# Dummy matmuls at the start, another split and load order of the gate values, another order of the first head's projections

### What does this kernel compute?

```python
proj = x @ w_in                                   # x: (2, 4096, 2048)
q_a, k_a, v_a, z_a, u_g, v_g, z_g, q_c, z_c, g_logit = jnp.split(proj, split_at, axis=-1)
y_a = _moba_attention(q_a, k_a, v_a) * jax.nn.silu(z_a)
# spatial gate: v normed after gelu, mixed inside chunks of 128 positions
u = jax.nn.gelu(u_g)
v = _layer_norm(jax.nn.gelu(v_g), ln_v_g, ln_v_b)
mixed = jnp.einsum('gts,bcsgd->bctgd', w_causal, vc) + b_s.T[None, None, :, :, None]
y_g = u * mixed.reshape(b, s, SGU_WIDTH) * jax.nn.silu(z_g)
y_c = _memory_attention(q_c, mem_k, mem_v) * jax.nn.silu(z_c)
merged = gates[:, :, 0] * (y_a @ w_branch_attn) + gates[:, :, 1] * (y_g @ w_branch_sgu) + gates[:, :, 2] * (y_c @ w_branch_mem)
x = _layer_norm(DN_ALPHA * x + merged @ w_out, ln_g, ln_b)
```

### What was edited?

Three things are changed. (1) TensorE runs 48 matmuls of 128 columns on the tile of ones into PSUM bank 7 before the first real matmul; nobody reads the result. (2) The gate values are made in five parts of 2, 4, 4, 4 and 2 chunks in place of four parts of 4, and inside a part all inputs and first-half weights are loaded ahead of the second-half weights. VectorE so has four rounds of 16 additions in place of three. (3) In head 0 the projections zg and u and the mix come ahead of z, with the mix between the two halves of u; the weights are streamed and ScalarE works in that order too.

```diff
--- before.py
+++ after.py
@@ -99,6 +99,8 @@
 LAST = {half: max(i for i, u in enumerate(UNITS) if u[0] == half) for half in range(2)}
 FIRST = {half: min(i for i, u in enumerate(UNITS) if u[0] == half) for half in range(2)}
 LAG = 4
+
+WARM = 48
 
 
 def k_pos(g, r):
@@ -268,7 +270,7 @@
         W = []
         for c in range(8):
             W += [("q", 0, wA[0])] * (c == 7) + [("mk", c, wmk[c]), ("mv", c, wmv[c])]
-        W += [("z", 0, wA[24]), ("zg", 0, wA[48]), ("u", 0, wA[32])]
+        W += [("zg", 0, wA[48]), ("u", 0, wA[32]), ("z", 0, wA[24])]
         for h in range(1, 8):
             W += [("q", h, wA[h]), ("zg", h, wA[48 + h]), ("u", h, wA[32 + h]), ("z", h, wA[24 + h])]
         for c in range(4):
@@ -283,6 +285,8 @@
 
         KV_ON_ACT = lambda t, half: (t + half) % 2 == 0
 
+        VG_PARTS = [(0,), (1, 2), (3, 4), (5, 6), (7,)]
+
         PIECES = [[slice(w * j, w * j + w) for j in range(2048 // w)] for w in [1024] * 7 + [512]]
         O_ORDER = [(tt, q) for tt in range(2) for q in range(3)] + [(0, 3), (1, 3)] + [(tt, q) for tt in range(2, 8) for q in range(4)]
         ALL8, SCORES, SIDE, PAIR = tuple(range(8)), (4, 5, 6, 7), (4, 5, 6, 7, 3), (6, 7)
@@ -297,17 +301,19 @@
                 h.dma_start(out=xT[:, kc:kc + 1, :], in_=xo[0][:, kc:kc + 1, :]).then_inc(l_xo[kc].handle, l_xo[kc].up(by=16))
                 load_vg(0, kc, kc, kc + 1)
             load_vg(1, 0, 0, 2)
-            for i in range(1, 8):
-                h.dma_start(out=xT[:, 2 * i:2 * i + 2, :], in_=xo[i]).then_inc(l_xo[i + 1].handle, l_xo[i + 1].up(by=16))
-                load_vg(0, i + 1, 2 * i, 2 * i + 2)
-                load_vg(1, i, 2 * i, 2 * i + 2)
+            for pairs in VG_PARTS[1:]:
+                for i in pairs:
+                    h.dma_start(out=xT[:, 2 * i:2 * i + 2, :], in_=xo[i]).then_inc(l_xo[i + 1].handle, l_xo[i + 1].up(by=16))
+                    load_vg(0, i + 1, 2 * i, 2 * i + 2)
+                for i in pairs:
+                    load_vg(1, i, 2 * i, 2 * i + 2)
             e.wait_ge(l_vg[1][6])
             for hd in range(8):
                 if hd == 2:
                     e.wait_ge(l_vg[1][7])
                 h.dma_start(out=wk_sb[hd], in_=wA[8 + hd]).then_inc(l_wk[hd].handle, l_wk[hd].up(by=16))
             for half in range(2):
-                e.wait_ge(pe_proj, "vg", 3, 7, half)
+                e.wait_ge(pe_proj, "vg", 4, 7, half)
                 for j in range(2):
                     ks = slice(8 * j, 8 * j + 8)
                     s = l_va[half][j]
@@ -332,7 +338,7 @@
                     h.dma_start(out=memT, in_=memTl).then_inc(l_memT.handle, l_memT.up(by=16))
                 if g >= 1:
                     stream(("mk", g - 1), ("mv", g - 1))
-            stream(("q", 0), ("mk", 7), ("mv", 7), ("z", 0), ("zg", 0), ("u", 0))
+            stream(("q", 0), ("mk", 7), ("mv", 7), ("zg", 0), ("u", 0), ("z", 0))
             for hd in range(1, 8):
                 stream(("q", hd), ("zg", hd), ("u", hd), ("z", hd))
 
@@ -507,30 +513,35 @@
 
 
 
-            def vg_bank(four, tt, half):
-                who = (act_vg, tt, half) if four == 0 else (dve_vg, four, tt, half)
-                return banks.take(e, ALL8, ("vg", four, tt, half), who)
-
-            for four in range(4):
-                for i in (2 * four, 2 * four + 1):
+            e.wait_ge(dve_c, "ones")
+            for i in range(WARM):
+                h.matmul(PS[7][:, 0:128], lhsT=onesb[:], rhs=onesb[:], start=True, stop=True)
+
+            def vg_bank(part, tt, half):
+                who = (act_vg, tt, half) if part == 0 else (dve_vg, part, tt, half)
+                return banks.take(e, ALL8, ("vg", part, tt, half), who)
+
+            for part, pairs in enumerate(VG_PARTS):
+                k0, k1 = 2 * pairs[0], 2 * pairs[-1] + 1
+                for i in pairs:
                     for ks in ([(0,), (1,)] if i == 0 else [(2 * i, 2 * i + 1)]):
                         n = ks[0] if i == 0 else i + 1
                         e.wait_ge(l_xo[n])
                         e.wait_ge(l_vg[0][n])
                         for tt in range(8):
-                            if ks[0] == 4 * four:
-                                vg_bank(four, tt, 0)
+                            if ks[0] == k0:
+                                vg_bank(part, tt, 0)
                             for kc in ks:
-                                m = h.matmul(PS[tt][:, :], lhsT=xT[:, kc, tt * 128:(tt + 1) * 128], rhs=wB[:, 0, kc, :], start=kc == 4 * four, stop=kc == 4 * four + 3)
-                            if ks[-1] == 4 * four + 3:
-                                m.then_inc(pe_proj.handle, pe_proj.up("vg", four, tt, 0))
-                for i in (2 * four, 2 * four + 1):
+                                m = h.matmul(PS[tt][:, :], lhsT=xT[:, kc, tt * 128:(tt + 1) * 128], rhs=wB[:, 0, kc, :], start=kc == k0, stop=kc == k1)
+                            if ks[-1] == k1:
+                                m.then_inc(pe_proj.handle, pe_proj.up("vg", part, tt, 0))
+                for i in pairs:
                     e.wait_ge(l_vg[1][i])
                 for tt in range(8):
-                    vg_bank(four, tt, 1)
-                    for kc in range(4 * four, 4 * four + 4):
-                        m = h.matmul(PS[tt][:, :], lhsT=xT[:, kc, tt * 128:(tt + 1) * 128], rhs=wB[:, 1, kc, :], start=kc == 4 * four, stop=kc == 4 * four + 3)
-                    m.then_inc(pe_proj.handle, pe_proj.up("vg", four, tt, 1))
+                    vg_bank(part, tt, 1)
+                    for kc in range(k0, k1 + 1):
+                        m = h.matmul(PS[tt][:, :], lhsT=xT[:, kc, tt * 128:(tt + 1) * 128], rhs=wB[:, 1, kc, :], start=kc == k0, stop=kc == k1)
+                    m.then_inc(pe_proj.handle, pe_proj.up("vg", part, tt, 1))
 
 
             for hd in range(8):
@@ -628,13 +639,13 @@
                             transpose_sel(ALL8, 0)
 
 
-            proj(ALL8, "z", 0, 0)
-            proj(ALL8, "z", 0, 1)
             proj(ALL8, "zg", 0, 0)
             proj(ALL8, "zg", 0, 1)
             proj(ALL8, "u", 0, 0)
+            mix(ALL8, 0)
             proj(ALL8, "u", 0, 1)
-            mix(ALL8, 0)
+            proj(ALL8, "z", 0, 0)
+            proj(ALL8, "z", 0, 1)
 
 
             def score(hd, ui):
@@ -795,7 +806,7 @@
             for half in range(2):
                 for tt in range(8):
                     v = gv[:, tt, half * 512:(half + 1) * 512]
-                    e.wait_ge(dve_vg, 3, tt, half)
+                    e.wait_ge(dve_vg, 4, tt, half)
                     h.activation(out=v, in_=v, func=AF.Gelu_apprx_tanh).then_inc(act_proj.handle, act_proj.up("vg", tt, half))
             for hd in range(8):
                 if hd >= 4:
@@ -853,13 +864,13 @@
                             h.copy(out=vst[g % 2][:, 4 * half:4 * half + 4, t, :], in_=PS[banks.of("v", g, t, half)][:, :].rearrange("p (a b) -> p a b", a=4)).then_inc(
                                 act_kv.handle, act_kv.up("v", g, t, half))
 
-            for half in range(2):
-                e.wait_ge(st_v[0][half], 6)
-            gated("z", 0, sz[0], AF.Silu)
             e.wait_ge(st_k[0], 6)
             e.wait_ge(st_k[1], 7)
             gated("zg", 0, szg, AF.Silu)
             gated("u", 0, gu, AF.Gelu_apprx_tanh)
+            for half in range(2):
+                e.wait_ge(st_v[0][half], 6)
+            gated("z", 0, sz[0], AF.Silu)
 
             def qc_in(c):
                 hc = c // 2
@@ -955,16 +966,16 @@
         def dve_program(h):
             e = Engine(h)
             h.memset(onesb[:], 1.0).then_inc(dve_c.handle, dve_c.up("ones"))
-            for four in range(1, 4):
+            for part in range(1, 5):
                 for half in range(2):
                     for tt in range(8):
                         v = gv[:, tt, half * 512:(half + 1) * 512]
-                        e.wait_ge(pe_proj, "vg", four, tt, half)
-                        if four == 1:
+                        e.wait_ge(pe_proj, "vg", part, tt, half)
+                        if part == 1:
                             e.wait_ge(act_vg, tt, half)
                         else:
-                            e.wait_ge(dve_vg, four - 1, tt, half)
-                        h.tensor_tensor(out=v, in0=PS[banks.of("vg", four, tt, half)][:, :], in1=v, op=ALU.add).then_inc(dve_vg.handle, dve_vg.up(four, tt, half))
+                            e.wait_ge(dve_vg, part - 1, tt, half)
+                        h.tensor_tensor(out=v, in0=PS[banks.of("vg", part, tt, half)][:, :], in1=v, op=ALU.add).then_inc(dve_vg.handle, dve_vg.up(part, tt, half))
             for half in range(2):
                 for tt in range(8):
                     e.wait_ge(act_proj, "vg", tt, half)
```

### What does the profiler show before the change?

One profiled execution on the slowest core, in us unless ns is written; L12 is line 12 of the kernel. 1 busy time (PEld: TensorE's weight loads), 2 busy tenths in 40 slices (PEclk: granted clock), 3 DMA queues, 4 the chain that ended last, 5 costly groups with the idle time before them and its releaser, 6 DMA issues.

```text
span 1694.1 us, 23763 instructions; the slowest of 8 cores (1686.4 to 1694.1 us)
## 1 busy us (share of the span) xinstructions
PE 1650.2 (97%) x8500; PEld 795.4 (47%) x8648; DVE 623.4 (37%) x1186; ACT 403.0 (24%) x691; POOL 115.0 (7%) x221
## 2 busy tenths in 40 slices
PE   6999999999999899999999999999999999999997
PEld 2444555555555444444444444444444444444443
DVE  1773121111112255555455435421221221311587
ACT  2210100000100355666555522401111011011000
POOL 3100000000000000000000010011010110100000
PEclk9999999999999999999999999999999999999999
DMA  9997254444473766577576462446657484541931
GB/s 135 156 188 121 85 98 83 84 92 89 92 131 67 165 132 153 131 165 161 110 170 142 79 100 40 84 77 99 101 88 117 69 132 74 80 77 39 262 145 76
DMA packets 80721, 190.07 MB, mean 112 GB/s; under 512 B 12704, under 2 KB 42016, under 8 KB 74720
## 3 DMA queue, kind: packets, MB, share of 16 engines
q0 software_dynamic: 31248, 110.18, 41.2%
q1 hardware_dynamic: 49360, 78.36, 16.1%
HBM read 273.09 MB, written 25.59 MB: 176 GB/s over the span
## 4 chain that ended last, share of the span: by engine, by line
PE 89%; DMA 6%; DVE 1%; issue 1%; ACT 1%; POOL 1%; SPq 0%; DVEq 0%; ACTq 0%; POOLq 0%
PE ps L566 36%; PE ps L764 10%; PE ps L621 10%; PE ps L606 9%; PE ps L774 6%; PE ps L550 3%; PE ps L542 3%; PE ps L646 3%; PE ps L661 3%; DMA R_MG<-wBvg 2%; PE ps L614 2%; DMA R_MG<-v_scr 1%; PE ps L682 1%; DMA R_P<-wmv 1%; ACT R_P L881 1%
## 5 line engine op out<-in xcount | busy, mean ns | idle before, releaser
L566 PE MATMUL ps<-R_XT,R_P 128*128 128x512 bf16 x2991 | 695.1, 380 | 7.4 <-DVE R_P L1121 3.0
L566 PEld LDWEIGHTS ps<-R_XT,R_P 128*128 128x128 bf16 x3072 | 298.0, 98 | 348.8 <-issue 11.4
L881 ACT ACTIVATE R_P<-ps 128x512 bf16<-128x512 f32 (+2 forms) x320 | 162.0, 557 | 36.6 <-PE ps L646 31.5
L764 PE MATMUL ps<-R_Y,R_P 128*128 128x512 bf16 x752 | 167.4, 379 | 0.8
L606 PE MATMUL ps<-R_P,R_Y 128*128 128x384 bf16 x1024 | 167.7, 326 | 0.0
L621 PE MATMUL ps<-R_MG,R_P 128*128 128x512 bf16 x751 | 165.9, 379 | 0.9
L916 ACT ACTIVATE R_P<-ps 128x512 f32<-128x512 f32 x96 | 57.3, 597 | 418.4 <-PE ps L566 399.5
L1266 DVE TENSOR_TENSOR rden<-ps,R_P 128x512 f32<-128x512 f32 x32 | 22.1, 691 | 320.0 <-PE ps L764 298.6
L1158 DVE TENSOR_TENSOR R_P<-R_P 128x512 bf16<-128x512 bf16 (+2 forms) x336 | 117.8, 374 | 46.5 <-ACT R_P L881 39.4
L606 PEld LDWEIGHTS ps<-R_P,R_Y 128*128 128x128 bf16 x1024 | 100.2, 98 | 67.1
L764 PEld LDWEIGHTS ps<-R_Y,R_P 128*128 128x128 bf16 x768 | 75.1, 98 | 90.9 <-issue 0.5
(11 more groups left out here) (122 smaller groups left out, 1103.5 us busy)
## 6 DMA issues: line engine op xcount, KB each, us to landing
R_P<-wA POOLq DMA_DIRECT2D x96, 512.0 KB, 6.1
R_P<-xc POOLq DMA_DIRECT2D x8, 1536.0 KB, 14.9
R_P<-wbr POOLq DMA_DIRECT2D x48, 256.0 KB, 4.7
R_MG<-kT_scr SPq DMA_DIRECT2D x8, 1024.0 KB, 6.7
R_MG<-v_scr SPq DMA_DIRECT2D x8, 1024.0 KB, 11.3
kT_scr<-R_P SPq DMA_DIRECT2D x8, 768.0 KB, 3.8
v_scr<-R_P SPq DMA_DIRECT2D x16, 384.0 KB, 3.0
R_Y<-wA POOLq DMA_DIRECT2D x8, 512.0 KB, 20.8
```

The source lines that it names most:

```text
L566: i = h.matmul(PS[bank_of[name]][:, :], lhsT=ws[sl][:, kc, :], rhs=xT[:, kc, half * 512:(half + 1) * 512], start=kc == 0, stop=kc == 15)
L764: i = h.matmul(PS[b][:, :], lhsT=wbr_sb[fc % 2][br][:, kc, :], rhs=Y[:, br * 8 + kc, half * 512:(half + 1) * 512], start=kc == 0, stop=kc ...
L881: h.activation(out=pT[k % 8][:, 0:w], in_=PS[banks.of("s", hd, ui)][:, 0:w], func=AF.Exp, scale=SCALE_A).then_inc(act_exp.handle, act_exp. ...
```

### What were the times without the change?

| what | value |
|---|---|
| median time | 1699.79 us |
| fastest run | 1698.64 us |
| profiled execution: own time | 1695.69 us |
| profiled execution: span of the slowest core | 1694.1 us |
| TensorE busy (share of the span) | 1650.2 us (97%) |
| VectorE busy | 623.4 us (37%) |
| ScalarE busy | 403.0 us (24%) |
| HBM read over the span | 273.09 MB |

### What happened to the run time?

The kernel needs nearly the same time, 0.39% less.

The changed kernel takes 1691.94 us, the median of 6 runs (1688.96 to 1749.63), against 1698.95 us for the kernel before in the same comparison. The ratio is 0.9961, with a 95% interval of 0.9949 to 0.9973: faster by 5 to 9 us, a small gain clear of the noise. (The highest time of the six is that of a disturbed execution, which the ratio leaves out.) The profiled execution took 1691.37 us, and its slowest core spans 1689.8 us (1694.1 us before). The mean span of the eight cores fell from 1690.8 to 1684.8 us.

The account below looks back on a forecast made before the run. The prediction took the kernel to be bound by TensorE, busy for 97% of the span. From 1699.8 us it took off 1.5 us for the start and 0.5 us for head 0, about 1698 us, range 1692 to 1702 us.

Parts of the forecast that it names:

- the loads set the pace at the start: Start: a pair of chunks lands every 7.6 us, while TensorE needs only 7 us for its 32 matmuls.
- what counts is how much work is left when each lands: Start: 24.2 us were left after 49.56 us before; less work left after late loads gains 1 to 2 us.
- pairs 4 and 6 would have set the end at 71.2 and 72.6 us: Start, new order: pair 4 at 40.1 us leaves 144 matmuls, pair 6 at 55.3 us leaves 80, against 73.73 us before.
- what the dummy matmuls save ends in waits for loads anyway: Before the first load: dummies may make the first real matmuls quicker, but those end in waits for loads; no size given.
- the additional 16 additions on VectorE have idle time to go into: Start: VectorE's 16 more additions fit into its idle time; no cost was put in the sum.
- the own keys need their banks only later: End of the start: the own keys need their banks only later than the additional additions; no cost in the sum.
- the 3.0 us for the mix's bank go and come back as a wait for the values: Head 0: the 3.02 us wait goes, but values still land at 585.86 us, so it returns there; 0 to 1 us gained.
- the other way out, about 1703 us: Strongest contrary case: longer idle before the values lowers TensorE's clock and the load order delays pair 2 or 4.

### Why was the prediction right in direction and short in size?

The main cause of the measured gain is the start. The gate values are now begun in a part of one pair of chunks, and pair 2's input and first-half weights are loaded ahead of pair 1's second-half weights. With these two alone the kernel took 0.9966 of the time before (interval 0.9951 to 0.9981), against 0.9961 with the whole change. The own keys, the next stage, then began at 69.25 us in place of 73.07 us on the mean of the cores. The earlier start of the own keys has two terms ("now" is the kernel with the parts and the load order alone):

- Work per load, 1.9 us. Before, the last wait was for pair 1 on six of eight cores; on the mean of all eight it ended at 19.07 us, and 240 matmuls of 0.216 us (51.8 us) were left. Now it is for pair 2, over at 24.07 us (the mean of seven cores; the eighth did not wait), with 208 left (44.9 us): 70.9 against 69.0 us. In the whole change pair 2 was there at 24.75 us, and the own keys began at 69.82 us.
- The clock behind that wait, 2.0 us. Before, TensorE stood idle for 3.1 us on the mean ahead of pair 1 (1.9 to 4.0 us), and the next 16 matmuls took 5.6 us in place of 3.6 us, with the granted clock at 0.69 over that stretch on core 6. Now the second half of pair 0 fills that time, the wait for pair 2 is 2.1 us at most, and the 16 matmuls behind it take 3.6 us on every core that waits. Core 1 of the kernel before, then core 3 of the kernel with parts and load order alone (its L531 is the same matmul):

```profile
18.23 6.48 PE L524 MATMUL ps<-R_MG,R_XT 128*128 128x512 bf16 x16 [3.61 <-DMA R_MG<-wBvg]
```

```profile
23.99 3.61 PE L531 MATMUL ps<-R_MG,R_XT 128*128 128x512 bf16 x16 [1.03 <-DMA R_MG<-wBvg]
```

The sum is 72.9 against 69.0 us, and measured were 73.07 and 69.25 us. The mean span fell by 4.6 us over the timed runs, 0.8 us more than these 3.8 us; with about 1 us from one execution to the next, and stages read from one execution each, that difference is not clear of noise. The load order is needed for both terms: with the same parts and the loads in the old order the wait for pair 2 ended 1.8 us later, the low clock was back on six of eight cores, and the own keys began at 72.22 us with a ratio of 0.9989 (0.9976 to 1.0003). The new load order with the old four parts was not tried. How the gain divides between the two terms rests on the sum above. A test of the clock term alone (the kernel before, with added matmuls in the idle time ahead of pair 1) brought the low clock's 16 matmuls to 3.61 us on four cores only, and the own keys 0.95 us forward, but the kernel gained nothing (ratio 1.0011, 0.9997 to 1.0024).

The forecast was 1698 us with a range of 1692 to 1702 us, from 1699.79 us for the kernel before. The measured median, 1691.94 us, lies 0.06 us below that range, and 1699.79 us times the measured ratio, 1693.2 us, lies just inside it. The sum forecast a gain of 1.8 us, and the measured ratio is worth 6.6 us: the direction was right, and only the width of the range reaches the result. The points one by one:

- That the loads set the pace at the start, and that what counts is how much work is left when each lands: right, and the sum above is made that way. The step that failed is the size of this term: 1 to 2 us were forecast, and with parts and load order alone the own keys came 3.8 us sooner. The landing times were carried forward at 7.6 us a pair from one core, the slowest, which waited once more at 49.56 us. By that rate pairs 4 and 6 would have set the end at 71.2 and 72.6 us. No core of the changed kernel waited for either: the loads were ahead of that rate. Carried on, it puts the second-half weights of pair 6, which come two loads of 1.9 us behind its first half at 55.3 us, at 59.1 us, and they had landed at 54.6 us on the mean of the cores (55.3 us at the latest). In the kernel before, six of the eight cores had their last wait at pair 1 already. And the low clock behind the wait stood in the row that was used (16 matmuls in 5.30 us, where 3.61 us is the rule), but had no term in the sum.
- That what the dummy matmuls save ends in waits for loads anyway: right. Without them the kernel took 0.9958 of the time before, with them 0.9961. They can raise the clock for the first real matmuls (on core 6, 8 of them took 1.89 us after an idle time of 1.1 us), but the next chunk lands no sooner. On core 5 the engine stood idle for 4.07 us behind the dummies, and the first 16 real matmuls took 6.20 us, as long as on the slowest core without dummies.
- That the additional 16 additions on VectorE have idle time to go into, and that the own keys need their banks only later: right but for a trifle. VectorE is busy for 632.6 us in place of 623.4 us, and TensorE does not wait at the own keys. On the slowest core of the changed kernel it waited once, for 0.48 us, for an addition to empty a bank.
- That in head 0 the 3.0 us for the mix's bank go and come back as a wait for the values, with 0 to 1 us gained: the mechanism is right on the cores where the values are late: the slowest core waited 4.49 us for them. On five of eight cores they were there in time, and the whole gain stayed: that part of the change takes 2.4 us off the mean span when made alone, and 2.5 us when added to the rest (1687.3 to 1684.8 us). The kernel's time is that of the slowest core, so alone it gave a ratio of 1.0000 (0.9979 to 1.0020), and on top of the rest its share lies inside the intervals. The forecast of 0 to 1 us thus agrees with the time as far as the intervals tell, but it was read from one core and does not describe the others.
- That the other way out, about 1703 us, would come from a longer idle time ahead of the values that lowers the clock, and from a load order that delays pair 2 or 4: the clock did fall on the cores that wait. In the slowest core's first products after the wait a matmul of 512 columns took 0.63 us in place of 0.38 us. It did not undo the gain. The load order did not delay pair 2 but brought it 1.8 us forward (24.07 against 25.90 us with the same parts).

On the clock the Trainium skill, "TensorE: Matmul & The Clock Gate", section "HAM oscillation — how this bites in real kernels", says that matmuls shorter than the DMA wait behind them let TensorE be throttled again, so that the next tile starts slow. The traces of this case agree: 16 matmuls, 3.1 us of waiting, and then 5.6 us in place of 3.6 us for the next 16. The same page, in "Why this matters for your kernels", advises dummy matmuls ahead of a measurement; the kernel without them (0.9958 against 0.9961) shows that ahead of this stage, which waits for loads, they bring nothing.

### What carries over to other kernels?

Where loads pace a stage, find the last wait on every core, and add to its time the work that is left behind it and the slow matmuls that follow the idle time; a change is worth what it takes from that sum. Order loads so that the operand that opens most new matmuls comes next, and keep some ready work to fill the gap, since here real work in the gap kept the clock up where it counts, and dummy work ahead of the first load did not. With eight cores look at all of them: a wait that ends late on two or three cores sets the time, while the mean says that the change works.

### What did the runs show of the hardware that was not expected?

- The same loads, in another order, were through sooner. The second-half weights of pair 6, which stand in the same place of both orders, had landed at 56.5 us before and at 54.3 us with the new parts and load order alone (means of the eight cores, read from GpSimd's next issue). With the same parts and the old load order it was 55.9 us. Why the order matters to the rate was not tested.
- Head 0's values, 1 MB, took 18 to 25 us from issue to landing from one core of the changed kernel to another, and up to 27 us in the other runs, where the median of such loads is 9 to 11 us. Holding back the four mask loads issued last did not change that.
- Dummy matmuls that end too soon do not hold the clock: in the kernel before with added matmuls in its idle time, 24 of them ran at full clock (1.50 us), and after 3.0 us of idle time the next 16 real matmuls took 5.30 us. Idle times of 2.3 to 3.0 us ended so on four cores, and behind 2.2 to 2.4 us the 16 took 3.61 us on the other four.
